# All second halves of weights made on VectorE, and two factors of the own input applied in one VectorE operation

### What is the reference?

```python
sh1, sc1, gt1, sh2, sc2, gt2 = split(silu(c) @ w_ada + b_ada)
h = rms_norm(x, g_mix) * (1 + sc1) + sh1
cv, cg, q, k, v, og, a_low = split(h @ w_in)
u = causal_depthwise_conv(cv * sigmoid(cg), conv_w) + conv_b
y_conv = silu(layer_norm(u, ln_g, ln_b))
log_a = log_sigmoid(a_low @ w_a2 + b_a2) / 16
o = gated_linear_attention(q, k, v, log_a)      # causal, with a running state
y_gla = rms_norm(o, gla_norm_g) * silu(og)
x = x + gt1 * (concat(y_conv, y_gla) @ w_out)
h = rms_norm(x, g_ffn) * (1 + sc2) + sh2
x = x + gt2 * ((silu(gate) * up) @ w_ffn_out)   # gate, up = split(h @ w_ffn_in)
out = rms_norm(x, g_final) * (1 + scf) + shf    # shf, scf from c as well
```

### What does the change do?

The 24 second halves that GpSimd made are made by VectorE: 16 of the 17 blocks of `FIRST`, two `og`, four `wo`, and the first gate and up block. The multiplications of `xo` by `xrs` (GpSimd) and by `gain1` (ScalarE) become one VectorE operation per block, put right behind the one that makes `gain1`, ahead of the last sums for `sh1`. At one place in the tiles of earlier tokens, two second halves stand where five convolution steps stood; those steps move to the end of the convolution.

```diff
-BY_POOL = set(FIRST[1:] + GATES[2:] + WOUT[1::2] + ["ga0", "up0"])
...
         @block.gpsimd
...
-            xn_a.wait(pool, "rstd")
-            for k in range(KD):
-                xr_p.done(pool.tensor_tensor(xo[:, k], xo[:, k], xrs[:], ALU.mult), f"xr{k}")
             xn_p.wait(pool, "ss3")
             zero_p.done(pool.memset(st[:], 0.0), "st")
-            for n in range(AHEAD):
-                second_part(STREAM[n])
-            for n, name in enumerate(FIRST):
-                if STREAM[n + AHEAD] in FIRST:
-                    second_part(STREAM[n + AHEAD])
...
-                if i >= PT - 1:
-                    second_part(f"og{i - PT + 1}")
-            for name in GATES[CT - 1:] + WOUT + FFN[:2]:
-                second_part(name)
         @block.scalar
...
-                h_a.wait(act, f"gain{k}")
+                xr_v.wait(act, f"xr{k}")
...
-            gain_v.wait(act, "gain1")
-            for k in range(KD):
-                xr_p.wait(act, f"xr{k}")
-                h_a.done(act.activation(xo[:, k], xo[:, k], ACT.Copy, scale=mods["gain1"][:, k:k + 1]), f"gain{k}")
         @block.vector
             def second_part(name):
-                if name in BY_POOL:
-                    return
...
+                    gain_v.wait(dve, "gain1")
+                    xn_a.wait(dve, "rstd")
+                    for j in range(KD):
+                        xr_v.done(dve.scalar_tensor_tensor(xo[:, j], xo[:, j], mods["gain1"][:, j:j + 1], xrs[:],
+                                                           ALU.mult, ALU.mult), f"xr{j}")
...
+                if k == 1:
+                    second_part(STREAM[1])
+            second_part(STREAM[2])
...
                 if i in (PT - 1, PT):
                     second_part(f"og{i - PT + 1}")
+                elif i == PT + 1:
+                    second_part("og2")
+                    second_part("og3")
                 else:
                     some_convolution(2)
...
             second_part("wo0")
+            second_part("wo1")
...
             second_part("wo2")
             conv_norm(2)
+            second_part("wo3")
             second_part("wo4")
...
             for n in range(NCH):
-                if n == 1:
-                    second_part("wo6")
+                second_part(f"wo{5 + n}")
...
+            second_part("wo7")
             second_part("ga0")
             second_part("up0")
```

More of the change, by code:

```diff
@@ L348, in build_program @@
         out_done = sem("out_done")
-        split_hi, split_lo_v, split_lo_p, used = (sem(n) for n in ("split_hi", "split_lo_v", "split_lo_p", "used"))
+        split_hi, split_lo, used = (sem(n) for n in ("split_hi", "split_lo", "used"))
         set_v = Line(sem("set_v"), ["ones", "eps", "aT"] + [f"mask{l}" for l in range(len(LEVELS) + 1)] + ["eaT", "ksum"])
@@ L361, in build_program @@
         xn_p = Line(sem("xn_p"), [f"ss{q}" for q in range(4)])
-        xr_p = Line(sem("xr_p"), [f"xr{k}" for k in range(KD)])
+        xr_v = Line(sem("xr_v"), [f"xr{k}" for k in range(KD)])
         h_v = Line(sem("h_v"), [f"lo{k}" for k in range(KD)])
-        h_a = Line(sem("h_a"), [f"{s}{k}" for s in ("gain", "hi") for k in range(KD)])
+        h_a = Line(sem("h_a"), [f"hi{k}" for k in range(KD)])
         wk_a = Line(sem("wk_a"), [f"hi{k}" for k in range(KD)])
@@ L436, in split @@
         def split(engine, name):
-            if name in BY_POOL:
-                engine.wait_ge(split_lo_p, [n for n in STREAM if n in BY_POOL].index(name) + 1)
-            else:
-                engine.wait_ge(split_lo_v, [n for n in STREAM if n not in BY_POOL].index(name) + 1)
+            engine.wait_ge(split_lo, PLACE[name] + 1)
         def through(engine, name):
@@ L518, in _ @@
         def _(pool):
-            def second_part(name):
-                if name not in BY_POOL:
-                    return
[L522 to L525, removed]
             zero_p.done(pool.memset(qd[:], 0.0), "qd")
-            xn_a.wait(pool, "rstd")
-            for k in range(KD):
-                xr_p.done(pool.tensor_tensor(xo[:, k], xo[:, k], xrs[:], ALU.mult), f"xr{k}")
             xn_p.wait(pool, "ss3")
             zero_p.done(pool.memset(st[:], 0.0), "st")
-            for n in range(AHEAD):
-                second_part(STREAM[n])
-            for n, name in enumerate(FIRST):
-                if STREAM[n + AHEAD] in FIRST:
-                    second_part(STREAM[n + AHEAD])
-                if n == 3:
-                    m0_p.wait(pool, f"sh1-{KD // 2 - 1}")
-                    zero_p.done(pool.memset(ql[:], 0.0), "ql")
+            m0_p.wait(pool, f"sh1-{KD // 2 - 1}")
+            zero_p.done(pool.memset(ql[:], 0.0), "ql")
             set_v.wait(pool, "ksum")
@@ L897, in second_part @@
                 dve.tensor_tensor(lo[:, n % SPLIT], raw[:, n % RAW], hi[:, n % SPLIT].bitcast(F32),
-                                  ALU.subtract).then_inc(split_lo_v, 1)
+                                  ALU.subtract).then_inc(split_lo, 1)
             set_v.done(dve.memset(ones[:], 1.0), "ones")
```

### What does the profiler show before the change?

How to read it: one execution, slowest core, us unless ns; L and a number is a source line. 1 busy time by engine, 2 the same in 40 slices (tenths; PEclk the granted TensorE clock), 3 DMA queues, 4 the chain that set the end, 5 groups by cost and what they waited for, 6 DMA issues and landing times.

```text
span 535.6 us, 9731 instructions; the slowest of 8 cores (529.9 to 535.6 us)
## 1 busy us (share of the span) xinstructions
PE 451.1 (84%) x2962; PEld 407.7 (76%) x2962; DVE 419.9 (78%) x588; ACT 274.5 (51%) x471; POOL 125.5 (23%) x75
## 2 busy tenths in 40 slices
PE   0726996887698998797979798899999999999991
PEld 0425996866587888687878667899999999999990
DVE  0788899996889699999997466778677875876537
ACT  1335675805366567666564755734535354443514
POOL 0095756900212221313251233200000000000003
PEclk9999998979869699999999899999999999999997
DMA  7999766544186466554342582399868967886302
GB/s 218 307 323 342 252 184 218 176 138 148 69 270 220 125 208 207 178 169 153 125 120 65 191 319 95 110 300 324 289 197 304 295 231 257 283 281 198 120 0 78
DMA packets 30147, 108.31 MB, mean 202 GB/s; under 512 B 3457, under 2 KB 4114, under 8 KB 29842
## 3 DMA queue, kind: packets, MB, share of 16 engines
q1 hardware_dynamic: 29106, 104.04, 59.9%
q10 hardware_dynamic: 992, 3.67, 2.2%
HBM read 106.64 MB, written 1.05 MB: 201 GB/s over the span
## 4 chain that ended last, share of the span: by engine, by line
PE 54%; issue 17%; DVE 15%; ACT 8%; POOL 2%; DMA 2%; ACTq 1%; DVEq 1%; POOLq 0%; SPq 0%
PE bank L1716 22%; PE bank L1365 8%; PE bank L1367 7%; PE bank L1366 7%; DVE conv L1138 3%; POOL xo_sb L532 2%; DMA xo_sb<-xo 2%; PE bank L1541 2%; PE bank L1375 2%; DVE lo L897 1%; DVE pacc L1062 1%; PE bank L1628 1%; DVE e_ka L1182 1%; ACT hi L588 1%; PE bank L1451 1%
## 5 line engine op out<-in xcount | busy, mean ns | idle before, releaser
L897 DVE TENSOR_TENSOR lo<-raw,hi 128x1024 fp32r<-128x1024 f32 x99 | 122.1, 1252 | 56.2 <-ACT hi L588 56.2
L588 ACT ACTIVATE hi<-raw 128x1024 fp32r<-128x1024 f32 x123 | 126.6, 1048 | 47.1 <-PE bank L1367 47.1
L1716 PE MATMUL bank<-h_hi,hi 128*128 128x256 f32 x352 | 98.5, 280 | 2.2 <-DVE h_lo L1290 1.7
L1716 PE MATMUL bank<-h_hi,lo 128*128 128x256 f32 x352 | 97.9, 278 | 0.0
L1716 PE MATMUL bank<-h_lo,hi 128*128 128x256 f32 x352 | 97.9, 278 | 0.0
L524 POOL TENSOR_TENSOR lo<-raw,hi 128x1024 fp32r<-128x1024 f32 x24 | 64.9, 2718 | 56.1 <-ACT hi L588 56.0
L1716 PEld LDWEIGHTS bank<-h_hi,hi 128*128 128x128 f32 x352 | 66.1, 188 | 3.8 <-issue 2.7
L1716 PEld LDWEIGHTS bank<-h_lo,hi 128*128 128x128 f32 x352 | 66.6, 189 | 0.9
L1716 PEld LDWEIGHTS bank<-h_hi,lo 128*128 128x128 f32 x352 | 66.1, 188 | 0.0
L1062 DVE SCALAR_TENSOR_TENSOR pacc<-ada_sb,cact,pacc 128x1024 f32<-128x1024 f32 x42 | 57.8, 1376 | 7.9 <-DMA ada_sb<-ada 6.4
L1138 DVE SCALAR_TENSOR_TENSOR conv<-u,vecs_sb,conv 128x256 f32<-128x256 f32 x120 | 58.4, 536 | 0.0
(11 more groups left out here) (232 smaller groups left out, 1031.5 us busy)
## 6 DMA issues: line engine op xcount, KB each, us to landing
ada_sb<-ada SPq DMA_DIRECT2D x48, 512.0 KB, 5.5
raw<-wfi SPq DMA_DIRECT2D x44, 512.0 KB, 5.4
raw<-wfo SPq DMA_DIRECT2D x22, 512.0 KB, 5.5
raw<-win SPq DMA_DIRECT2D x21, 512.0 KB, 5.7
ada<-ada SPq DMA_DIRECT2D x16, 512.0 KB, 6.7
raw<-xt SPq DMA_DIRECT2D x14, 512.0 KB, 3.9
raw<-xn SPq DMA_DIRECT2D x14, 512.0 KB, 4.5
raw<-wout SPq DMA_DIRECT2D x8, 512.0 KB, 3.9
```

What stands on the lines that cost most here:

```text
L588: act.activation(hi[:, n % SPLIT], raw[:, n % RAW], ACT.Copy).then_inc(split_hi, 1)
L897: dve.tensor_tensor(lo[:, n % SPLIT], raw[:, n % RAW], hi[:, n % SPLIT].bitcast(F32), ALU.subtract).then_inc(split_lo_v, 1)
L1716: ins = pe.matmul(bank[f % 3][:, o:o + OWN], w_part[:, s, c], h_part[:, k], start=o == k == n == 0, stop=k == KD - 1 and n == 2, skip_grou ...
```

### What were the times without the change?

| | before |
|---|---|
| time, median of 3 (lowest to highest) | 542.64 us (536.41 to 559.98) |
| profiled execution: time, span of its slowest core | 537.18 us, 535.6 us |
| PE / PEld busy | 451.1 us (84%) / 407.7 us (76%) |
| DVE / ACT / POOL busy | 419.9 us (78%) / 274.5 us (51%) / 125.5 us (23%) |
| second halves on DVE (L897) | 99, 1252 ns each |
| second halves on POOL (L524) | 24, 2718 ns each |

### What was expected?

Nearly full VectorE, with TensorE waiting for it, was taken to bound 40 to 125 us, and TensorE the FFN. Gains of about 8 and 1 us gave 537 - 9 = 528 us, 529 with some noise, range 518 to 540.

### What happened to the run time?

New time over old: 1.016, so slower.

The changed kernel took 546.99 us (median of 4 runs, 545.59 to 548.22). The ratio is 1.016, 95% interval 1.011 to 1.021: longer, not shorter. It is taken against the faster runs of the kernel before, whose four runs beside it took 536.41, 542.64, 559.98 and 560.93 us. That number can be understood only with the clock of each core: in each of the four runs of the changed kernel four to six cores took 542.5 to 546.6 us and the others 519.4 to 529.0, and in the profiled one the long cores had TensorE at 0.81 through most of the FFN.

A forecast was written before the change was run, and what follows sets the result against it.

The forecast's parts named there:

- VectorE's operations stretch while GpSimd subtracts: Between 40 and 125 us: a 128x256 VectorE operation takes 0.41 us alone, 2.61 us inside three GpSimd subtractions.
- the sum that was forecast: VectorE's stretch loss in the ql, lev and h_lo groups, 14 x 0.44 + 7 x 0.58 + 8 x 0.74 = 16 us.
- its estimate: VectorE's whole stretch loss, with pacc, sh_bc, g_cum and the other lev operations added: 30 us, which the change takes off.
- The forecast's way to a longer time: If GpSimd does not cause the stretch, 33 us of added work lie on full VectorE: about 552 us; chance of slower 0.07.
- VectorE ends the first projections about 7 us earlier: 40 to 125 us: 30 us of stretch goes, 19 us of second halves and 4 us of products come.
- TensorE so waits 8 us less: 40 to 125 us: of TensorE's 13 us of waiting for convolution input and own tokens' second halves, about 8 go.
- gains 1 us more by a steadier clock: Steadier TensorE work may save another 1 us through the granted clock, 0.75 to 0.9 behind the waits.
- `h_lo` comes some 3 us earlier: Own tokens' second halves complete some 3 us earlier, since the 12 us chain of GpSimd products ahead of them shrinks.
- the later eight halves cancel: Near og and w_out: eight second halves add 10 us to VectorE, which has idle time and loses some 8 us to stretch.
- as was forecast for wo7 (2 us): Near w_out: wo7 comes late in VectorE's order and may hold TensorE for 2 us.
- the FFN stays bound by TensorE: In the FFN: TensorE remains the limit; no gain or loss of time is put there.

### Why was the prediction wrong in the outcome, and mostly right up to the FFN?

The main cause of the longer time is TensorE's granted clock in the FFN: in the profiled run of the changed kernel four cores, in two neighbouring pairs, had 0.81 there instead of 1.00 from 340 to 492 us, and the FFN of the slowest took 219.6 us instead of the 199.1 of a core at 1.00. Some 20 us were lost there, against some 9 gained ahead of it. The other three runs have four or six cores with spans as long (long means over 540 us here); the clock of these is on record only as a mean over the run, 0.858 to 0.918, against 0.952 to 0.967 in the profiled run of before. With the FFN's weights made zero by the same instructions, the clock of the profiled run was 1.00 in the FFN on all cores, and the change took 529.5 us against 538.3 us for the kernel before with the same zeros. The forecast of 529 us was met where the 16 halves of the first projections were on VectorE and no core was long: 528.2 us in one run with the own factors moved as well, 527.9 us with the halves alone.

- *That VectorE's operations stretch while GpSimd subtracts* was right. Without GpSimd's subtractions `ql` fell from 868 to 416 ns, `h_lo` from 1209 to 511, the products of `lev` from 1015 to 425: 6.3 + 5.6 + 4.1 = 16 us, the sum that was forecast; the other operations that it named (`pacc`, `sh_bc`, `g_cum`, the rest of `lev`) gave 14.5 us more, and 30 in all was its estimate. The Trainium skill, page SBUF — State Buffer, section SBUF: two separate sides, has the rule, a port pair that VectorE and GpSimd lock for whole instructions; the 0.41 and 2.61 us of one 128x256 subtraction agree. The forecast's way to a longer time, that the stretch was not GpSimd's doing, fell with this.
- *That VectorE ends the first projections about 7 us earlier, and that TensorE so waits 8 us less and gains 1 us more by a steadier clock,* was right but for the clock: VectorE ends them at 119.6 us instead of 129.3 on core 0, and of TensorE's 13 us of waiting some 7 went. The clock was 0.95 in the mean from 26 to 130 us, as before. The 16 halves bring it: with them alone on VectorE the kernel took 527.9 us, ratio 0.983 (0.978 to 0.988).
- *That `h_lo` comes some 3 us earlier because the GpSimd chain of products ahead of it shrinks* had the size right (complete at about 47 us instead of 50, in the mean of the cores) and the cause wrong. With the products alone moved to VectorE the kernel took 537.0 us, ratio 0.999, and `h_lo` was complete at 50.9 to 54.7 us, no earlier than before (49.5 to 51.3). With the 16 halves alone moved, and the products still on GpSimd, it was complete at 44.7 to 46.4 us: it is earlier because it is no longer stretched.
- *That the later eight halves cancel* was right: moved alone they gave a ratio of 1.000 (0.998 to 1.002). TensorE does wait 2.5 us for a late half near w_out, as was forecast for wo7 (2 us), and it is made up for.
- *That the FFN stays bound by TensorE, and so keeps its length* is the step that failed. TensorE bound it, but the sum put the cost of a lower clock there at nothing, because the profile of before had 1.00 in the FFN on all cores; the run showed 0.81 on four cores and 20.5 us more. That profile was one draw: on one chip the kernel before had cores at spans over 540 us in 5 of 7 runs, on a second in 1 of 17, on a third in 0 of 19. The range of 518 to 540 us left no room for such cores, though the times of before, 536.41 to 559.98 us, showed a spread of 24 us that no row explained.

How often such cores come was in part the change's doing. On the second chip its first part (16 halves and the own factors) had them in 6 of 7 runs, against 1 of 17 of the kernel before and 3 of 13 with the later eight halves alone. On the first chip the whole change had them in 4 of 4 against 5 of 7, which decides nothing by itself. But the lower clock also came ahead of the FFN, where it cost little, and there the two kernels differ on both chips: of the cores that were not long, a mean clock below 0.93 stood on 12 of 16 with the change against 2 of 42 before on the first chip, and on 18 of 40 with the first part against 2 of 132 on the second. In the profiles such cores show 0.77 to 0.83 from 150 to 250 us. Zero FFN weights do not remove this: on the first chip 22 of 30 cores that were not long had such a mean with the whole change and 16 of 32 with the first part alone, against 6 of 38 before.

Which of the first part's two edits brings the lower clock, and by what, stays open. On the third chip neither edit alone had a long core (0 of 4 and 0 of 10 runs), and the whole change started 9 us later had them in 2 of 12, but the kernel before had none in 19 there, so that chip can hardly tell. The measured 1.016 is not what the change's own instructions cost: at equal clock they save some 9 us, and the lower clock in the FFN takes some 20.

### What carries over to other kernels?

Moving simple two-input work from GpSimd to a VectorE that looks full can make VectorE faster: look at what the same operation takes with and without GpSimd beside it, before adding up busy times. For a long stretch that TensorE bounds without a gap, read the granted clock of every core and the spread of all runs, and give the forecast a second branch at the lower clock; compare two kernels core by core at equal clock, and only then by the slowest core.

### What was not expected of the hardware?

- The lower clock came by neighbouring pairs (0 and 1, 2 and 3, and so on), not by dies: spans of 542.6 and 542.8 us beside 520.3 and 524.6 us on cores 0 to 3 in one run.
- It cost little where VectorE was the limit: cores with 0.77 to 0.83 from 150 to 250 us ended at 523.0 to 527.4 us, the others of that run at 521.7 to 525.7, which is 1.6 us in the mean, against some 20 us in the FFN.
- It ended while the work that it slowed went on: on the slowest core the clock was back at 1.00 from 494 us, and TensorE was full until 530 us.
- Its frequency differed between the chips (5 of 7, 1 of 17, 0 of 19 runs of the same kernel) and with the values multiplied: on the first chip 5 of 7 runs of the kernel before had long cores with the real FFN weights, and 1 of 5 with zeros; with the change it was 4 of 4 and 1 of 4.
